# Dilated attention values computed token-major in four banks, early output products, identity products at three stage ends

**Profile.** The page is one execution under the profiler, slowest core; times in us unless marked ns, Lnnn a source line. Parts: engine busy times, 40 slices in busy tenths (PEclk is TensorE's granted clock), DMA queues, the critical chain, the costliest instruction groups (busy, mean ns, idle before and its releaser), DMA issues.

```text
span 3802.9 us, 50067 instructions
## 1 busy us (share of the span) xinstructions
PE 3621.9 (95%) x19324; PEld 2946.7 (77%) x19324; DVE 1925.5 (51%) x3902; ACT 1436.0 (38%) x2538; POOL 107.4 (3%) x183
## 2 busy tenths in 40 slices
PE   7989989999999999999999989999899998889999
PEld 6779976788887888777777768888788886678887
DVE  5856746555455545555555544333433345764333
ACT  3251132432233222465556543223332234863222
POOL 0000001010001000000000000000000000000000
PEclk9999999999998999999999989999999999999999
DMA  6200036235543554211111212232223221012222
GB/s 243 95 1 1 1 128 226 89 121 176 187 147 125 192 177 146 81 67 51 51 51 50 73 54 89 89 111 89 90 83 117 72 75 45 2 45 89 87 91 78
DMA packets 47161, 359.77 MB, mean 95 GB/s; under 512 B 5217, under 2 KB 5601, under 8 KB 28129
## 3 DMA queue, kind: packets, MB, share of 16 engines
q1 hardware_dynamic: 23472, 269.31, 19.4%
q0 software_dynamic: 23472, 87.50, 6.9%
HBM read 354.69 MB, written 2.10 MB: 94 GB/s over the span
## 4 chain that ended last, share of the span: by engine, by line
PE 84%; DVE 8%; issue 3%; ACT 3%; DVEq 1%; DMA 0%; PEld 0%; ACTq 0%; PEldq 0%; POOL 0%; SPq 0%; POOLq 0%
PE bank L843 22%; PE bank L848 21%; PE bank L849 21%; PE bank L1679 5%; PE bank L2012 1%; PE bank L2029 1%; PE bank L2000 1%; PE bank L984 1%; PE bank L2485 1%; PE bank L2452 1%; DVE w_lo_sb L1280 1%; PE bank L1988 1%; PE bank L805 1%; PE bank L823 1%; PE bank L2474 1%
## 5 line engine op out<-in xcount | busy, mean ns | idle before, releaser
L843 PE MATMUL bank<-x_hi_sb,w_hi_sb 128*128 128x512 f32 x2936 | 1174.4, 400 | 59.6 <-DVE x_lo_sb L1422 15.7
L849 PE MATMUL bank<-x_hi_sb,w_lo_sb 128*128 128x512 f32 x2936 | 1151.4, 392 | 0.0
L848 PE MATMUL bank<-x_lo_sb,w_hi_sb 128*128 128x512 f32 x2936 | 1151.1, 392 | 0.0
L843 PEld LDWEIGHTS bank<-x_hi_sb,w_hi_sb 128*128 128x128 f32 x2936 | 555.5, 189 | 211.5 <-issue 66.1
L1103 ACT ACTIVATE w_hi_sb<-slab_sb 128x1024 fp32r<-128x1024 f32 (+2 forms) x555 | 507.1, 937 | 499.4 <-PE bank L843 312.0
L1280 DVE TENSOR_TENSOR w_lo_sb<-slab_sb,w_hi_sb 128x1024 fp32r<-128x1024 f32 (+2 forms) x555 | 580.8, 1078 | 187.4 <-ACT w_hi_sb L1103 172.2
L849 PEld LDWEIGHTS bank<-x_hi_sb,w_lo_sb 128*128 128x128 f32 x2936 | 555.0, 189 | 119.6
L848 PEld LDWEIGHTS bank<-x_lo_sb,w_hi_sb 128*128 128x128 f32 x2936 | 556.1, 189 | 109.2
L1446 DVE TENSOR_TENSOR hid_sb<-silu_gate_sb,bank 128x512 f32<-128x512 f32 x110 | 75.6, 687 | 602.1 <-PE bank L849 602.1
L843 PE MATMUL bank<-hid_hi_sb,w_hi_sb 128*128 128x512 f32 x880 | 342.8, 390 | 0.0
L849 PE MATMUL bank<-hid_hi_sb,w_lo_sb 128*128 128x512 f32 x880 | 342.6, 389 | 0.0
(11 more groups left out here) (361 smaller groups left out, 3742.4 us busy)
## 6 DMA issues: line engine op xcount, KB each, us to landing
slab_sb<-weights SPq DMA_DIRECT2D x79, 2048.0 KB, 7.9
keep_sb<-ada POOLq DMA_DIRECT2D x133, 512.0 KB, 4.5
slab_sb<-weights SPq DMA_DIRECT2D x44, 1536.0 KB, 6.5
slab_sb<-weights SPq DMA_DIRECT2D x20, 1280.0 KB, 6.0
tables_sb<-ada POOLq DMA_DIRECT2D x14, 512.0 KB, 6.2
work_sb<-ada POOLq DMA_DIRECT2D x13, 512.0 KB, 8.0
h_sb<-x SPq DMA_DIRECT2D x4, 512.0 KB, 6.7
out<-h_sb SPq DMA_DIRECT2D x8, 256.0 KB, 2.0
```

What stands on the lines that cost most here:

```text
L843: mm = pe.matmul(out, w_hi[p][:, w], hi, start=first, stop=False)
L848: pe.matmul(out, w_hi[p][:, w], lo, start=False, stop=False)
L849: return pe.matmul(out, w_lo[p][:, w], hi, start=False, stop=last)
```

**Old kernel.**

| what | value |
|---|---|
| median of 3 runs | 3812.08 us (3808.28 to 3814.58) |
| the profiled execution | 3804.64 us, span 3802.9 us |
| TensorE matmul busy | 3621.9 us, 95% of the span, 19324 instructions |
| VectorE busy | 1925.5 us, 51% |
| ScalarE busy | 1436.0 us, 38% |
| mean granted TensorE clock | 0.978 |
| chain that ended last | TensorE 84%, VectorE 8%, issue 3%, ScalarE 3% |

**Reference program.**

```python
def dilated_mixer(u, w_qkv, q_gain, k_gain, w_o):
    qkv = (u @ w_qkv).reshape(b, s, N_DIL, 3, N_HEADS, HEAD_DIM)
    for g in range(N_DIL):
        q = rope(rms_norm(qkv[:, :, g, 0], q_gain[g]))
        k = rope(rms_norm(qkv[:, :, g, 1], k_gain[g]))
        o, lse = dilated_attention(q, k, qkv[:, :, g, 2], DIL_WINDOWS[g], DIL_RATES[g])
        ...
    w = jax.nn.softmax(jnp.stack(lses, axis=0), axis=0)
    o = jnp.sum(w[..., None] * jnp.stack(outs, axis=0), axis=0)
    return o.reshape(b, s, N_HEADS * HEAD_DIM) @ w_o
```

**Modification.** The value weights of a pair are stored as 3 x 128 columns per slab of input features. TensorE takes tokens as the stationary operand, and makes the three groups' values of one block of 128 tokens in one bank, four blocks in four banks (two of the projections' ring, two of the scores' ring); the value transposes go. Query and key tiles come first, the values last; their sums are at steps 8, 16 and 24. The operands of group 1 get a second buffer. In the last turn the output products begin at step 4 instead of 7. Three stage ends get 25 identity products each. ScalarE's and VectorE's orders follow.

```diff
         d_qk = [[[cut(work, 8192 + 1024 * par + S * x, S) for x in range(2)],
-                 *([cut(work, 10240 + 1024 * (g - 1) + S * x, S) for x in range(2)] for g in (1, 2))] for par in range(2)]
+                 [cut(work, 10240 + S * x, S) if par == 0 else cut(tables, N_DILATED + S * (1 + x), S) for x in range(2)],
+                 [cut(work, 11264 + S * x, S) for x in range(2)]] for par in range(2)]
...
-            def turn_values(g):
-                pe.wait_ge(v_ready, e.nth(v_ready))
-                t = e.give(tp, e.tp)
-                for b in range(NB):
-                    mm = pe.transpose(turn_bank[t][:, b * P:(b + 1) * P], d_vt[g % 2][:, b * P:(b + 1) * P], ident)
-                mm.then_inc(tp.full[t], 1)
...
-                    if m in (8, 18, 26):
-                        sums()
-                    if m in (22, 23):
-                        turn_values(m - 22)
+                    if m in (8, 16, 24):
+                        sums(m == 24)
...
-                    if m >= 7:
+                    if m >= 4:
                         early_product()
...
-            for t in range(9):
+            for t in range(6):
...
+            e.slab.next()
+            seats = [e.give(e.A, e.acc) for _ in range(2)]
+            seats += [e.give(e.S, e.sc) for _ in range(2)]
+            rings = [e.A, e.A, e.S, e.S]
+            for i in range(PARTS):
+                p = e.take(part, e.part)
+                for b in range(NB):
+                    out, tokens = rings[b].bank[seats[b]][:, 0:3 * P], slice(b * P, (b + 1) * P)
+                    for kt in (2 * i, 2 * i + 1):
+                        w = slice(kt % 2 * 3 * P, (kt % 2 + 1) * 3 * P)
+                        mm = pe.matmul(out, x_hi[:, kt, tokens], w_hi[p][:, w], start=kt == 0, stop=False)
...
+                        pe.matmul(out, x_lo[:, kt, tokens], w_hi[p][:, w], start=False, stop=False)
+                        mm = pe.matmul(out, x_hi[:, kt, tokens], w_lo[p][:, w], start=False, stop=kt == KT - 1)
+                    if i == PARTS - 1:
+                        mm.then_inc(rings[b].full[seats[b]], 1)
+                    if i < 2 and b % 2 == 1:
+                        between(18 + 2 * i + b // 2)
+                    if (i, b) == (2, 1):
+                        between(24)
+                e.owed = p
...
+            def value_blocks():
...
+                    for b, (ring, seat) in enumerate([(e.A, e.acc)] * 2 + [(e.S, e.sc)] * 2):
+                        s = e.take(ring, seat)
+                        x = act.activation(d_v[:, :, b, :], ring.bank[s][:, 0:3 * P].rearrange("p (g d) -> p g d", g=3),
+                                           ACT.Copy)
...
             w_hi_part(14)
+            value_blocks()
+            if last:
+                act_w_hi(e, 0, D)
...
             mask(2)
             w_lo_part(6)
-            out_tile(4, 5)
+            rope(1, 0)
             weigh(2)
-            out_tile(6)
             out_part(1)
             mask(3)
-            rope(1, 0)
             w_lo_part(7)
+            rope(1, 1)
             weigh(3)
...
             pe_sums_open(e, crosses[0])
+            pe_stay_busy(e, 25)
             e.stage_end("w_co")
...
             pe_ffn(e, cross=crosses[1])
+            pe_stay_busy(e, 25)
             e.stage_end("ffn_down")
...
             pe_ffn(e)
+            pe_stay_busy(e, 25)
             e.stage_end("ffn_1")
```

More of the change, by code:

```diff
@@ L210, in weight_stream @@
     w_in = np.concatenate([slabs_by_tile(w_in[:, :20 * P]), ends[None]], 0)
-    qkv = x["a_w_qkv_2"][0].reshape(D, 3, 3, PAIRS, P).transpose(0, 3, 1, 2, 4).reshape(D, -1)
+    qkv = x["a_w_qkv_2"][0].reshape(D, 3, 3, PAIRS, P).transpose(0, 3, 1, 2, 4)
+    qk = slabs_of(qkv[:, :, :, 0:2].reshape(D, -1), P).reshape(PAIRS, 2, 3, P, D).transpose(0, 1, 3, 2, 4)
+    v = slabs_of(qkv[:, :, :, 2].reshape(D, -1), 3 * P).reshape(PAIRS, 1, P, 3 * D)
+    qkv = np.concatenate([qk.reshape(PAIRS, 2, P, 3 * D), v], 1).reshape(-1, P, 3 * D)
     w_kv = x["w_kv_2"].reshape(D, 3, 2, P)
@@ L223, in weight_stream @@
         "w_cq": slabs_by_tile(x["w_cq"][0]), "w_co": slabs_by_tile(x["w_co"][0]),
-        "qkv": slabs_of(qkv, P).reshape(-1, 3, P, D).transpose(0, 2, 1, 3).reshape(-1, P, 3 * D), "a_w_o": slabs_by_tile(x["a_w_o_2"][0]),
+        "qkv": qkv, "a_w_o": slabs_by_tile(x["a_w_o_2"][0]),
         "w_kv": w_kv, "w_v": values, "phi": phi1, "phi2": phi2[None],
@@ L1965, in two_blocks @@
         d_sq = [cut(work, 16896, S), hid[:, 1, :]]
-        d_vt = [cut(tables, N_DILATED + S * (1 + i), S) for i in range(2)]
         d_inv = [inv, small[:, 208:256]]
@@ L2005, in values @@
                 if u == k == 0:
+                    pe.wait_ge(v_ready, e.nth(v_ready))
                     e.out_now = e.give(dil_out, e.out)
@@ L2014, in values, with sums @@
                 mm.then_inc(pv_done, 1)
-            def turn_values(g):
-                pe.wait_ge(v_ready, e.nth(v_ready))
-                t = e.give(tp, e.tp)
-                for b in range(NB):
-                    mm = pe.transpose(turn_bank[t][:, b * P:(b + 1) * P], d_vt[g % 2][:, b * P:(b + 1) * P], ident)
-                mm.then_inc(tp.full[t], 1)
-            def sums():
+            def sums(last):
                 pe.wait_ge(squared, e.nth(squared))
-                s = e.give(e.S, e.sc)
+                ring, seat = (e.A, e.acc) if last else (e.S, e.sc)
+                s = e.give(ring, seat)
                 for x in range(2):
@@ L2028, in sums @@
                         at = 2 * (x * NB + b)
-                        mm = pe.matmul(e.S.bank[s][:, at:at + 2], d_sq[x][:, b * P:(b + 1) * P], K("head2"),
+                        mm = pe.matmul(ring.bank[s][:, at:at + 2], d_sq[x][:, b * P:(b + 1) * P], K("head2"),
                                        start=True, stop=True)
-                mm.then_inc(e.S.full[s], 1)
+                mm.then_inc(ring.full[s], 1)
             def between(m):
@@ L2040, in between @@
                         spread(2)
-                        turn_values(2)
                     u, k = divmod(m - 10, 3)
@@ L2105, in pe_dilated @@
                 between(3 * t + 2)
+            e.slab.next()
[9 more added lines that the diff above has]
+                        mm = pe.matmul(out, x_hi[:, kt, tokens], w_hi[p][:, w], start=kt == 0, stop=False)
+                        if e.owed is not None:
+                            mm.then_inc(part.free[e.owed], 1)
+                            e.owed = None
+                        pe.matmul(out, x_lo[:, kt, tokens], w_hi[p][:, w], start=False, stop=False)
[7 more added lines that the diff above has]
+                e.owed = p
         def act_dilated(e, first=False, last=False, project=True, out=None):
@@ L2128, in swap_in @@
                     act_swap_in(e, d_sq[x], x == 1)
-            def value_tile(g):
+            def value_blocks():
+                if attending:
+                    e.sc.pos += 3 + 16
                 if project:
[L2132 to L2139, removed]
+                    e.sc.pos += 2
+                    for b, (ring, seat) in enumerate([(e.A, e.acc)] * 2 + [(e.S, e.sc)] * 2):
+                        s = e.take(ring, seat)
+                        x = act.activation(d_v[:, :, b, :], ring.bank[s][:, 0:3 * P].rearrange("p (g d) -> p g d", g=3),
+                                           ACT.Copy)
+                        if b == NB - 1:
+                            x.then_inc(v_ready, 1)
+                        act.drain().then_inc(ring.free[s], 1)
+                    e.acc.pos += 1
             def exp(u):
@@ L2162, in act_dilated @@
                 act_root_rows(e, tp, e.tp, rows_dilated)
-                values_turned(2)
-            out_part(0)
-            out_tile(0)
+            out_tile(0, 1, 2)
             swap_in(0, 0)
@@ L2168, in act_dilated @@
             exp(0)
-            out_tile(1, 2)
+            out_tile(3)
             swap_in(0, 1)
@@ L2172, in act_dilated @@
             exp(1)
+            out_tile(4)
             turned(0, 0)
-            out_tile(3)
-            value_tile(0)
+            out_tile(5)
             turned(0, 1)
-            out_tile(4)
+            out_tile(6)
             w_hi_part(6)
             turned(0, 2)
-            out_tile(5)
+            swap_in(1, 0)
+            turned(1, 0)
             exp(2)
-            turned(1, 0)
-            out_tile(6)
             out_part(1)
-            swap_in(1, 0)
+            turned(1, 1)
             w_hi_part(7)
-            turned(1, 1)
             turned(1, 2)
+            swap_in(1, 1)
+            turned(2, 0)
             exp(3)
-            turned(2, 0)
-            swap_in(1, 1)
             w_hi_part(8)
@@ L2194, in act_dilated @@
             out_part(2)
+            swap_in(2, 0)
             turned(2, 2)
@@ L2198, in act_dilated @@
             out_part(3)
-            value_tile(1)
+            w_hi_part(10)
             turned(3, 1)
+            w_hi_part(11)
             turned(3, 2)
```

(58 more changed lines are left out.)

**Forecast.** The prediction took TensorE, busy 95% of the span, to bound the kernel. Value products net -8, branch clock -2.5, early output products -2.5, identity products near zero, banks and rotations +2: about -11 us, so 3801 us, range 3791 to 3811.

**Outcome.** The edit cost 1.3% of the run time.

| | before | after |
|---|---|---|
| median | 3812.51 us | 3860.18 us (3859.23 to 3863.62) |
| ratio | | 1.0132, 95% interval 1.0118 to 1.0147 |
| profiled execution | 3804.64 us, span 3802.9 | 3863.62 us, span 3861.7 |
| granted TensorE clock | 0.978 | 0.971 |

A forecast was written before the change was run, and what follows sets the result against it.

The forecast's parts named there:

- the term set against the gain: Dilated stage: two gives of score banks and moved rotations ahead of the softmax weights, VectorE in the way: +2 us.
- Its premise: Dilated stage, 83 to 88 us per pair: the chain of waits runs almost wholly through TensorE's matmuls; their number and clock count.
- The path to slower: Rotations ahead of the weights, 1.5 us more per pair (+12), identity products delaying three barriers (+12): near 3820 us; slower 0.09.
- Early output products: Last half pair: three products of 0.68 us each move from the tail before the barrier into idle time, -2 to -3 us.
- Identity products: Three stage ends: 2 us lost, 4 gained, 1.5 lost; near zero, give or take 4; 25 products take 5.8 us.
- The 384-column products: Values: 96 products at about 0.174 us replace 72 of 512 columns, 16.7 for 16.4 us per pair, 2 to 3 us over eight.
- The clock behind the loop's branch: Loop's branch: full products now precede it; if the clock, 0.50 for 4 us twice, holds, 2 us return each time; counted -2.5.
- -8 and -2.5: Dilated stage: -8 us net from 24 transpose groups removed (10.5) against costlier value products (2 to 3); -2.5 from the branch's clock.

**Why the prediction was wrong.**

It was forecast that the kernel would gain about 11 us (3801 us); it lost 47.7 us.

**The step that failed** is the term set against the gain: that taking the banks for the values all at once, and rotations moved on VectorE, would cost 2 us in all. What stood there was a wait for a bank that the term does not name; with the clock that it cost it measured 52 us, and it is the main cause of the outcome. TensorE asked for four banks before its first value product. One of them held the third group's query tile until VectorE had rotated it, behind a chain that could start only once the column sums issued at step 16 were kept: one squaring and four copies on ScalarE (3.0 us), a transposed tile and a weight part's high part, its low part on VectorE (0.96 us), then the rotation. TensorE stood 4.6 to 4.9 us in each of the seven pairs with attention and 5.0 us in the first, and in the pair with attention that was worked out 2.9 us more went at half clock. With that bank given to the last of the four blocks, and each asked for when its block began, and nothing else changed, the kernel took 3807.95 us instead of 3860.18. With the full change and the rotation alone moved ahead of one weight part, the wait fell to 2.45 us and the time to 3834.44 us.

The prediction saw the danger in the wrong place. Its premise, that in the dilated stage the chain of waits runs almost wholly through TensorE's products, was read from the kernel before and did not hold once a bank was asked for this early: in every pair the chain then went through ScalarE and VectorE. It spoke of score banks, which were free in time, and not of the second bank of the projections' ring, and it took the wait for something that could cost 1.5 us a pair at worst. What would have found it is a walk through the ring: three banks, six tiles counted from 0, so the value blocks take the banks of tiles 3 and 4, and tile 4 is the third group's query; who reads tile 4 last, and what stands before that on each engine? The column sums had moved so close behind tile 4 that its first reader, ScalarE, idled 4.03 us for them. The path to slower that the prediction did describe, 12 us for late rotations and 12 for the identity products, adds up to about 3825 us from its own sum, not 3820; the measured time lies far beyond both.

**The price of a wait was read too low, too.** A wait was counted as its idle time. Here 4.9 us of idling brought 2.9 us more through the clock. The Trainium skill's page "TensorE: Matmul & The Clock Gate", section "HAM oscillation — how this bites in real kernels", tells of a kernel where the wait for a transfer in front of each tile throttles the engine again. The trace agrees for a wait of another kind, for a bank: the granted clock was 0.50 behind the wait in a pair and 1.00 twenty microseconds later.

**Early output products** (expected: 2 to 3 us gained by filling idle time) cost 5: beginning three steps later, all else as in the change, the kernel took 3854.82 us against 3860.18. The idle time was there, but the operands were not: TensorE waited 5.4 us for the second weight part, which ScalarE makes after an exponential and VectorE after the weighing behind it, and 2.8 us for the low part of an operand, with the attention's work behind these products in its order. The 5 us rest on four runs each that lie close together (3851.82 to 3858.41 against 3859.23 to 3863.62); by the traces the last turn is 3.0 us shorter.

**Identity products** (expected: near zero, +2 -4 +1.5 us, by 5.8 us for 25 of them) cost 9 us (5 to 13) alone in the kernel before (3819.95 us against 3809.25). The sign of each of the three places was right, and the sizes were not: +5.7, -2.7, +3.8 by the offsets of the traces, and +4.1, -2.7, +3.8 in the run with these products alone. At the first one they took 8.6 us, at least the first four at half clock, in front of a barrier at which TensorE had idled only 0.23 us in the kernel before. The second pays: there the engine used to stand 2.1 us before its sums, and sums, spread and the first products then ran at 0.50. That the first and third alone make the loss is read from the offsets and was not run by itself, and the offsets of that run add up to 5.2 us, so part of the 9 stays open.

**What held.** The 384-column products were sized rightly (0.173 us a product, 0.174 expected). The clock behind the loop's branch did hold, as was hoped. The values' arrangement, with the bank given late and without the two other parts, took 3793.13 us against 3808.81, a gain of 15.7 us where 10.5 was expected (-8 and -2.5). That is the right order of size, but not the sum as it was made up. A pair without a branch went from 83.1 to 81.4 us, 1.7 where the prediction's terms give 1.0 (three transpose groups at 0.44, less 0.3 for the products); in the kernel before, TensorE also waited 0.8 us in each pair for the low part of a weight part, and over the same pairs this wait is in no trace of the new arrangement (the line is of the kernel before, over six pairs):

```profile
PE bank L843 <- DVE w_lo_sb L1280: 5.0, 6, 0.8
```

The two pairs with a branch went from 87.6 to 83.1 and 82.4 us, 4.5 and 5.2, where the terms give about 2.3; the gap at the branch shrank too, from 1.88 and 1.98 us to 1.07 and 0.62. The first pair lost 1.5 us; it still waits 1.8 us for tile 4's bank. Why the gap shrank and why the wait for the low part went was not tested; the short sum products no longer stand before the branch.

**What to carry to other kernels.**

When several buffers of a ring are asked for at once, the last reader of the slowest one releases the whole group; ask for each at its first use, and give the one that comes free last to the block that starts last. Here both were done together. By an estimate from 0.173 us a product, asking late alone would have put only six products, 1.0 us, ahead of the second block, and left most of the 4.9 us; another order with all four asked for at once would have left all of it. Before reordering tiles, follow each bank through the ring to its last reader, and count what stands in front of that reader on its own engine. Work put into another's idle time was not free here where its operands were late or it did not hold the clock; count each wait with the slow products behind it, and check that filler products are not themselves running at half clock.

**What the runs showed of the hardware that was not expected.**

The clock can fall in a stretch where no work differs. In the stage that makes the shared keys and values, the 64 compression products (62 columns each) took 12.39 us after the change, and the granted clock was 0.68 over the first ten microseconds:

```profile
2762.92 12.39 PE L2710 MATMUL bank<-work_sb,slab_sb 128*128 128x62 f32 x64
```

and the window:

```profile
2761.00:2771.00 10.00, 9.86 (x61) 9.89 (x62) 0.25 (x1) 1.82 (x3) 0.00 (x0) 0.68 0.01 2
```

In the profiled execution of before the same products took 7.0 us from the start of the first to that of the last, at 1.00:

```profile
L2692 PE MATMUL bank<-work_sb,slab_sb x64: 275/275/301, 2711.3 to 2718.3; 128*128 128x62 f32 x64
```

In the profiles of the five experiments, one of them the kernel before with only identity products added, it was 11.4 to 12.2 us. What stands before them is full products and then 16 of two columns in every kernel. One of these five kernels has the identity products and nothing else of the change, another has the values' arrangement alone, so no part of the change is common to them all, and the slow products are hardly an effect of it. The profiled execution of before (3804.64 us, while the median is 3812.51) seems to have had luck there: from the sum products before these (2709.47 before, 2761.14 after) to the small ones behind them (2726.93 and 2784.91) the offset of the two traces grew by 6.3 us. The two spans differ by 58.8 us where the medians differ by 47.7, and this place is 6.3 of it. Why the clock fell in six executions and not in the seventh is open.
